# TensorE's overflow branch between the last down product and the last sums, and the squares in front of the hyena summed on four column tiles

## The chip, the cores and the metric

The kernel runs on one core of one Trainium2 chip. The metric is the device time of one execution in microseconds (us). A core has five engines with instruction streams of their own: TensorE (PE; its weight loads are shown apart as PEld), VectorE (DVE), ScalarE (ACT), GpSimd (POOL) and SyncE (SP), which issues nearly all the transfers here.

## The reference

Two layers over 256 tokens of width 1024. Layer 0 mixes with attention and a state-space model, layer 1 with a hyena (a gated long convolution). After each mixer stands a mixture of experts (MoE) with 64 experts, 6 for each token, and one shared expert.

```python
for li in range(2):
    h = modulate(rmsnorm(x), sh1, sc1)
    mix = even_mixer(h, ...) if li == 0 else hyena_mixer(h, ...)
    x = x + g1 * mix
    h = modulate(rmsnorm(x), sh2, sc2)
    x = x + g2 * moe(h, ...)        # routed experts (silu(h Wg) * (h Wu)) Wd, weighted, plus the shared one
```

`rmsnorm` divides each token by the root of the mean of its 1024 squares, plus 1e-6. Everything is float32.

## The kernel before

**Layout.** The residual `xT` lies with the width on partitions: 8 tiles (KD) of 128 rows by 256 tokens (L). Weights stream from HBM into a ring of 6 slots. The order of the work on each engine is written out by hand, one block per engine, and engines meet at semaphores (`wait_ge`, `then_inc`).

**MoE.** `moe_pe(li)` goes through 22 groups of two or three experts (NG). For a group it picks the tokens' rows, turns them, multiplies by gate and up, turns the hidden rows, multiplies by down (`down_of`, float32, 32 rows on each of four column tiles, two halves of 512 columns), and adds the rows of the group before to their tokens (`to_tokens`) in four accumulator banks. A float32 product is recorded as two matmuls and two weight loads. The last group has no group after it to hide in. There the down products are issued in two halves; VectorE copies the first half out of PSUM (L1995), ScalarE the second, and `last_to_tokens` adds both with 8 float32 products of 128x128 by 256 columns, in four pairs. Behind each pair VectorE updates two tiles of `xT` (L2042). Below, "the last sums" are these 8 products.

**Overflow.** An expert's slots hold 64 or fewer tokens. Should one have more, every engine runs a loop over the experts (`more`), up to four times nested. `most_tokens` loads the largest count from SBUF into a register (L352), and `overflow` compares it and branches (L356). With the inputs that are timed no expert overflows, so each engine jumps over its loop. TensorE's loop holds 32 products a level, in four levels. TensorE loads the register behind the last down product, in program order, and branches behind the last sums. [...]

**Between layers.** After layer 0's MoE come the norms in front of the hyena. ScalarE squares each updated tile (`square_as_added`). `token_norms` then lets TensorE sum the squares token by token: 16 products with the squares as weights (128x128) and one column of ones, then, once ScalarE has the root and VectorE its reciprocal (`rr`), 2 products that spread `rr` over the partitions. VectorE scales `xT` by them (L1656), ScalarE shifts, and the hyena's first projection `project(0)` starts. SyncE waits for all 8 tiles of layer 0's `xT` (`moe_x`) and then issues the hyena's constants and the first two halves of the modulation weights (`ada_w`), which VectorE and, after `project(0)`, `ada_chunk` on TensorE need. Layer 1 ends with its last sums, VectorE's 8 updates and four transfers of the output.

The helper `mm` is one line (L704), so nearly all of TensorE's rows carry that line; L428 is `ada_chunk`, L1323 is ScalarE's helper `f`, L472 is SyncE's helper `load`.

## Time and profile before

| | us |
|---|---|
| runs | 1472.62, 1475.84, 1475.30 |
| median of the three | 1475.3 |
| the profiled execution | 1474.18 |
| its span, first to last instruction | 1472.3 |
| TensorE busy with matmuls | 1311.8 (89% of the span) |
| VectorE / ScalarE busy | 631.6 / 296.9 |
| mean granted TensorE clock | 0.961 of full |

The profiled execution lies 1.1 us below the median, and its time is 1.9 us more than its span; what lies outside the span is not touched by the change. A row of the timeline gives start, duration, engine, line, operation, what is written and read, how many, and in brackets how long the engine stood idle before and what released it. PEldq, ACTq and so on are the engine's sequencer. The granted clock is given as a share of 2.4 GHz; 0.50 is 1.2 GHz.

### The profile page before, as it was taken

To read this page: it belongs to the slowest core of one execution; us is meant where nothing else is said; L and a number is where in the kernel's file an instruction comes from. 1 tells how busy PE (TensorE), PEld (TensorE's weight loads), DVE (VectorE), ACT (ScalarE), POOL (GpSimd) and SP (SyncE) were. 2 spreads that over 40 slices of the span, in tenths; PEclk is the share of its full clock that TensorE was granted. 3 is DMA by queue.
4 is the path that set the end of the run, shared out by engine and by line. 5 is a ranking of instruction groups with operands and counts; after the bars stand their busy time and mean duration, and the time that the engine had idled before them with its cause. 6 is when DMAs were issued, how large, how long until landed. Compare 5 with 4: busy or idle time off the path is not lost.

```text
span 1472.3 us, 21785 instructions
## 1 busy us (share of the span) xinstructions
PE 1311.8 (89%) x9040; PEld 684.9 (47%) x9040; DVE 631.6 (43%) x1165; ACT 296.9 (20%) x504; POOL 66.7 (5%) x116
## 2 busy tenths in 40 slices
PE   4998868999999879888898999989999978888888
PEld 1444325764444334344346766875444433333334
DVE  5997733254433222232234688654443222232232
ACT  3236322321111111111112113031111111111110
POOL 0000681000000000000000000000000000000000
PEclk9999889999999999999997999999999999999999
DMA  9672972958999999999999772575899999999996
GB/s 379 251 179 75 175 283 92 397 226 341 400 422 421 429 423 428 428 430 426 429 419 324 289 256 94 233 323 223 355 422 421 425 428 428 428 430 427 427 426 246
DMA packets 50583, 502.78 MB, mean 341 GB/s; under 512 B 9324, under 2 KB 16236, under 8 KB 19820
## 3 DMA queue, kind: packets, MB, share of 16 engines
q1 hardware_dynamic: 49932, 499.18, 85.1%
q8 instruction: 76, 1.25, 0.3%
q10 hardware_dynamic: 544, 2.10, 0.3%
q14 instruction: 31, 0.25, 0.0%
HBM read 496.57 MB, written 4.69 MB: 340 GB/s over the span
## 4 chain that ended last, share of the span: by engine, by line
PE 59%; DMA 32%; DVE 4%; issue 2%; ACT 1%; SPq 1%; DVEq 0%; ACTq 0%
PE ps L704 54%; DMA arena<-in_w_experts 28%; DMA arena<-in_ada_w 4%; PE ps L428 2%; PE ps L1011 2%; SPq L472 1%; ACT arena L1323 1%; DVE arena L1941 1%; PE ps L749 0%; DMA arena<-in_mcst 0%; DVE arena L1775 0%; DVE arena L1776 0%; PE ps L957 0%; DVE arena L1793 0%; DVE arena L1773 0%
## 5 line engine op out<-in xcount | busy, mean ns | idle before, releaser
L704 PE MATMUL ps<-arena 128*32 128x512 f32 (+13 forms) x8220 | 1227.0, 487 | 138.5 <-issue 52.3
L704 PEld LDWEIGHTS ps<-arena 128*32 128x32 f32 (+6 forms) x8220 | 622.9, 131 | 728.8 <-issue 589.7
L1323 ACT ACTIVATE arena<-ps 128x512 f32<-128x512 f32 (+7 forms) x304 | 168.0, 553 | 943.2 <-PE ps L704 799.2
L1982 DVE SCALAR_TENSOR_TENSOR arena<-arena,ps 128x256 f32<-128x256 f32 x44 | 21.2, 481 | 242.1 <-ACT arena L1323 242.1
L1323 ACT ACTIVATE arena<-arena 128x256 f32<-128x256 f32 (+7 forms) x140 | 91.6, 680 | 162.8 <-DVE arena L2002 58.6
L2000 DVE CAST arena<-ps 128x512 bf16<-128x512 f32 x42 | 29.1, 692 | 164.9 <-PE ps L704 164.9
L1937 DVE COPY arena<-ps 128x512 f32<-128x512 f32 x44 | 30.4, 692 | 135.5 <-PE ps L704 135.5
L1970 DVE TENSOR_TENSOR arena<-arena 128x1024 bf16<-128x1024 f32 x42 | 51.5, 1225 | 37.3 <-ACT arena L1323 37.0
L694 POOL MEMSET arena<- 128x1 f32 x2 | 0.2, 102 | 1206.1 <-PE ps L1011 1206.1
L1011 PE MATMUL ps<-arena 128*128 128x128 f32 x352 | 52.8, 273 | 0.0
L2002 DVE TENSOR_TENSOR arena<-ps,arena 128x1024 f32<-128x1024 f32 x42 | 51.4, 1224 | 1.8 <-DVE arena L2000 0.4
L428 PE MATMUL ps<-arena 128*24 128x512 f32 x256 | 35.0, 646 | 11.5 <-DMA arena<-in_ada_w 11.5
L1941 DVE COPY arena<-ps 128x512 f32<-128x512 f32 x44 | 30.4, 692 | 26.2 <-PE ps L1011 26.2
L1011 PEld LDWEIGHTS ps<-arena 128*128 128x128 f32 x352 | 41.4, 141 | 0.0
L1990 DVE COPY arena<-ps 128x256 f32<-128x256 f32 x44 | 18.6, 422 | 26.6 <-PE ps L1011 26.6
L1323 ACT ACTIVATE arena<-ps,arena 128x512 f32<-128x512 f32 (+3 forms) x29 | 16.9, 584 | 39.5 <-PE ps L704 21.9
L1323 ACT ACT_TABLE_LOAD x15 | 19.2, 1283 | 22.1 <-PE ps L704 10.0
L1793 DVE TENSOR_REDUCE arena<-ps 128x1 f32<-128x512 f32 x16 | 11.1, 692 | 28.2 <-PE ps L704 27.9
L2117 DVE SCALAR_TENSOR_TENSOR arena<-arena 128x512 f32<-128x512 f32 x28 | 21.1, 752 | 1.8 <-DMA arena<-in_ada_w 0.8
L428 PEld LDWEIGHTS ps<-arena 128*24 128x24 f32 x256 | 6.4, 104 | 30.5 <-DMA arena<-in_ada_w 16.8
L1978 DVE TENSOR_SCALAR arena<-arena 128x256 bf16<-128x256 f32 (+1 forms) x44 | 15.2, 346 | 0.1
L651 POOL TENSOR_TENSOR arena<-arena 128x64 f32<-128x64 f32 (+4 forms) x21 | 12.4, 592 | 60.2 <-ACT arena L1323 58.7
(226 smaller groups left out, 475.3 us busy)
## 6 DMA issues: line engine op xcount, KB each, us to landing
arena<-in_w_experts SPq DMA_DIRECT2D x76, 3072.0 KB, 20.8
arena<-in_w_experts SPq DMA_DIRECT2D x52, 2048.0 KB, 19.5
arena<-in_w_experts SPq DMA_DIRECT2D x52, 1024.0 KB, 18.9
arena<-in_ada_w SPq DMA_DIRECT2D x40, 1024.0 KB, 6.1
arena<-in_hy_w_in SPq DMA_DIRECT2D x6, 2048.0 KB, 11.2
arena<-in_ada_w SPq DMA_DIRECT2D x4, 2048.0 KB, 22.3
arena<-in_w_shared SPq DMA_DIRECT2D x2, 3072.0 KB, 10.5
arena<-in_hy_w_out SPq DMA_DIRECT2D x1, 4096.0 KB, 13.3
```

The source lines that it names most:

```text
L428: last = pe.matmul(ps[32 * k:32 * k + 2 * GROUP, 7, :], scz[:, 4 * half + k, a:a + 2 * GROUP], ada_half(i, half)[:, k], start=i == first a ...
L704: return pe.matmul(out, lhsT, rhs, start=start, stop=stop, skip_group_check=skip)
L1011: return mm(out, in_, one, True, True) if first else pe.transpose(out, in_, one)
L1323: return act.activation(out, in_, func, **kw)
L1937: dve.tensor_copy(picked[:, 512:], ps[:, DN + 1, :]).then_inc(sem("picked_dve"), 1)
L1941: dve.tensor_copy(xgT[:, 4:8].rearrange("p k t -> p (k t)"), ps[:, DN + 1, :]).then_inc(sem("xt_dve"), 1)
L1970: tt(yb[:, 2], yr, yb[:, 1], SU).then_inc(sem("y_dve"), 1)
L1982: stt(hh, sg, wtab[:, n:n + 1], ps[:, GU, FF:2 * FF], M, M).then_inc(sem("h_done"), 1)
L1990: dve.tensor_copy(hT2.rearrange("p f t -> p (f t)"), ps[:, HT, 0:2 * P]).then_inc(sem("hT_ready"), 1)
L2000: ch(dve.tensor_copy(yb[:, 0, 0:512], ps[:, DN, :]))
L2002: tt(yr, ps[:, DN:DN + 2, :].rearrange("p b n -> p (b n)"), yb[:, 0], SU).then_inc(sem("y_dve"), 1)
L2117: ins = ts(ada_sums[n], w, c, None, M) if half == 0 and k == 0 else stt(ada_sums[n], w, c, ada_sums[n], M, AD)
```

## The change

Three things, all of them on TensorE's path around the end of a MoE.

1. In both layers TensorE loads the overflow register before the last group's down products instead of behind them.
2. In both layers the jump over the overflow loop comes right behind the down products. The last sums stand twice in the program: inside the loop's branch, ahead of the loop, for the case of an overflow, and behind the jump, under a second comparison, for the case of none. The second is the one that runs.
3. In front of the hyena the squares are summed another way. For each tile one product with 32 columns of ones as weights and the tile's 256 tokens as moving columns adds into one of four column tiles (partitions 0 to 31, 32 to 63, ...), so 8 products with two rounds on each column tile. ScalarE copies this 128x256 from PSUM to SBUF (`parts`, in the place of the first square tile), two products with `parts` as weights and one column of ones sum over partitions and bring the tokens onto partitions, and the root divides by 32 times the width, since every sum then stands 32 times. The spreading of `rr` is as before. The other norms (`token_norms` in both MoEs) are as before too.

```diff
-        def overflow(eng, body, most, s=1):
+        def overflow(eng, body, most, s=1, before=None):
             with eng.If(most > s * S):
+                if before is not None:
+                    before()
                 with eng.Fori(0, NE) as i:
                     body(s, i)
...
                     if n == NG - 1:
+                        most = most_tokens(li, pe)
                         down_of(n, (0,)).then_inc(sem("dn_mm"), 1)
                         down_of(n, (1,)).then_inc(sem("dn_mm"), 1)
                         break
...
-                most = most_tokens(li, pe)
-                pe.wait_ge(sem("oh_ready"), (li + 1) * NG)
-                pe.wait_ge(sem("y_dve"), 2 * (li + 1) * NG)
-                last_to_tokens((0, 1)).then_inc(sem("sc_mm"), 1)
...
+                def last_sums():
+                    pe.wait_ge(sem("oh_ready"), (li + 1) * NG)
+                    pe.wait_ge(sem("y_dve"), 2 * (li + 1) * NG)
+                    last_to_tokens((0, 1)).then_inc(sem("sc_mm"), 1)
...
-                overflow(pe, more, most)
+                overflow(pe, more, most, before=last_sums)
+                with pe.If(most <= S):
+                    last_sums()
+                pe.nop()
...
-            token_norms(12, 0, 1)
+            for k in range(KD):
+                pe.wait_ge(sem("squared"), 12 + k + 1)
+                g = k % 4
+                last = mm(ps[32 * g:32 * g + 32, 0, 0:L], ones[:, 0:32], sqX[:, k], k < 4, k >= 4, skip=True)
+            last.then_inc(sem("norm_mm"), 1)
+            pe.wait_ge(sem("rms_ready"), 5)
+            for t in range(2):
+                last = mm(ps[:, 0, t:t + 1], parts[:, t * P:(t + 1) * P], ones[:, 0:1], t == 0, True, skip=True)
+            last.then_inc(sem("norm_mm"), 1)
+            spread_roots(0, 1)
             project(0)
...
-            ch.then(rms(0, 2, 6, "norm_mm", out=at(r_st, 2)), "rms_ready")
+            act.wait_ge(sem("norm_mm"), 6)
+            ch.then(f(parts, ps[:, 0, 0:L], ACT.Copy), "rms_ready")
+            ch.then(rms(0, 2, 7, "norm_mm", width=32 * D, out=at(r_st, 2)), "rms_ready")
```

`spread_roots` is the second half of the former `token_norms`, unchanged. The other lines of the diff renumber semaphore counts.

## Rows read from the trace of the kernel before

**Rows 1.** The page: the chain that ended last, shares of the span by engine.
```profile
PE 59%; DMA 32%; DVE 4%; issue 2%; ACT 1%; SPq 1%; DVEq 0%; ACTq 0%
```

**Rows 2.** Timeline around the end of layer 0, 774 to 802 us.
```profile
777.19 0.16 PEld L704 LDWEIGHTS ps<-arena 128*32 128x32 f32 x8 [0.21 <-DVE arena L1990]
...
780.76 3.32 PEld L704 LDWEIGHTS ps<-arena 128*128 128x128 f32 x16 [0.84 <-issue]
...
781.93 3.47 DVE L2042 SCALAR_TENSOR_TENSOR arena<-ps,arena 128x256 f32<-128x256 f32 x8 [1.99 <-PE ps L704]
...
783.48 2.65 ACT L1323 ACTIVATE arena<-arena 128x1 f32<-128x1 f32 x9
785.42 0.34 SPq L472 DMA_DIRECT2D arena<-in_hcst  x1
...
788.02 6.99 PE L704 MATMUL ps<-arena 128*128 128x1 f32 x32 [3.54 <-issue]
...
788.70 9.96 SPq L472 DMA_DIRECT2D arena<-in_hcst  x14
795.05 0.26 ACT L1323 ACTIVATE arena<-ps,arena 128x2 f32<-128x2 f32 x1 [8.92 <-PE ps L704]
...
798.12 4.18 PE L704 MATMUL ps<-arena 128*128 128x256 f32 x9 [1.34 <-ACT arena L1323]
```

**Rows 3.** Lines L352 and L356, 770 to 800 us: TensorE's sequencer.
```profile
L352 PEldq TENSOR_LOAD <-arena x1: 487/487/487, 778.1 to 778.1; - x1
...
L352 PEldq SEQ_ASSERT  x1: 28/28/28, 778.9 to 778.9; - x1
...
L356 PEldq COMPARE_BRANCH  x1: 6337/6337/6337, 781.6 to 781.6; - x1
```

**Rows 4.** DMA queues in 785 to 786 us: packets, MB, share.
```profile
q8 instruction: 1, 0.02, 7.5%
```

**Rows 5.** Stretches: PE, PEld, DVE, ACT, POOL busy; granted clock; DMA share; GB/s.
```profile
780.40:783.70 3.30, 3.30 (x19) 2.60 (x15) 1.77 (x5) 2.10 (x4) 0.00 (x0) 1.00 1.04 442
...
787.20:790.60 3.40, 2.58 (x12) 2.58 (x13) 0.00 (x0) 0.00 (x0) 0.00 (x0) 0.50 0.83 274
...
800.80:804.20 3.40, 3.40 (x9) 2.70 (x8) 3.22 (x6) 0.00 (x0) 0.00 (x0) 0.50 1.00 207
804.30:807.70 3.40, 3.40 (x17) 2.97 (x16) 2.40 (x5) 0.00 (x0) 0.00 (x0) 1.00 1.00 326
```

**Rows 6.** The same view around a wait for expert weights.
```profile
497.00:500.40 3.40, 0.33 (x4) 0.16 (x8) 2.24 (x3) 1.20 (x2) 0.00 (x0) 1.00 0.97 398
500.50:503.80 3.30, 3.30 (x20) 0.87 (x16) 0.61 (x2) 0.00 (x0) 0.00 (x0) 0.50 1.00 412
```

**Rows 7.** The DMA issue in 806 to 806.5 us: us to landing.
```profile
arena<-in_ada_w SPq DMA_DIRECT2D x1, 1024.0 KB, 5.2
```

**Rows 8.** The chain of work, at the end of `project(0)`.
```profile
815.22 1.85 PE ps L428 x16
```

**Rows 9.** Timeline around the end of layer 1, 1456 to 1473 us.
```profile
1460.13 0.16 PEld L704 LDWEIGHTS ps<-arena 128*32 128x32 f32 x8 [0.21 <-DVE arena L1990]
1460.58 0.13 PEld L704 LDWEIGHTS ps<-arena 128*32 128x32 f32 x4 [0.30 <-issue]
...
1463.70 3.32 PEld L704 LDWEIGHTS ps<-arena 128*128 128x128 f32 x16 [0.84 <-issue]
```

**Rows 10.** Lines L352 and L356, 1456 to 1473 us: TensorE's sequencer.
```profile
L352 PEldq TENSOR_LOAD <-arena x1: 321/321/321, 1461.0 to 1461.0; - x1
...
L352 PEldq SEQ_ASSERT  x1: 18/18/18, 1461.6 to 1461.6; - x1
...
L356 PEldq COMPARE_BRANCH  x1: 3405/3405/3405, 1464.6 to 1464.6; - x1
```

**Rows 11.** DMA queues in 1465 to 1466 us.
```profile
q8 instruction: 1, 0.02, 6.1%
```

**Rows 12.** DMA queues in 1462 to 1463 us.
```profile
q8 instruction: 1, 0.02, 6.2%
```

More of the change, by code:

```diff
@@ L186, in program @@
         rr = at(r_st + 2, 2)
+        parts = sqX[:, 0]
         stx = at(r_row + 512, 512)
@@ L718, in token_norms, with spread_roots @@
                 last.then_inc(sem("norm_mm"), 1)
+                spread_roots(bank, use)
+            def spread_roots(bank, use):
                 pe.wait_ge(sem("rr_ready"), use + 1)
@@ L1168, in moe_pe @@
                         find_tokens(n + 1)
-                most = most_tokens(li, pe)
-                pe.wait_ge(sem("oh_ready"), (li + 1) * NG)
-                pe.wait_ge(sem("y_dve"), 2 * (li + 1) * NG)
-                last_to_tokens((0, 1)).then_inc(sem("sc_mm"), 1)
-                last_to_tokens((2, 3)).then_inc(sem("sc_mm"), 1)
-                pe.wait_ge(sem("y_act"), 2 * (li + 1) * NG)
-                last_to_tokens((4, 5)).then_inc(sem("sc_mm"), 1)
-                last_to_tokens((6, 7)).then_inc(sem("sc_mm"), 1)
+                def last_sums():
+                    pe.wait_ge(sem("oh_ready"), (li + 1) * NG)
+                    pe.wait_ge(sem("y_dve"), 2 * (li + 1) * NG)
+                    last_to_tokens((0, 1)).then_inc(sem("sc_mm"), 1)
+                    last_to_tokens((2, 3)).then_inc(sem("sc_mm"), 1)
+                    pe.wait_ge(sem("y_act"), 2 * (li + 1) * NG)
+                    last_to_tokens((4, 5)).then_inc(sem("sc_mm"), 1)
+                    last_to_tokens((6, 7)).then_inc(sem("sc_mm"), 1)
                 def more(s, i):
@@ L1476, in moe_act @@
                 square_as_added("x_mixed", KD * li)
-                ch.then(rms((4, 0)[li], 2, 4 + 4 * li, "norm_mm", out=at(r_st, 2)), "rms_ready")
+                ch.then(rms((4, 0)[li], 2, 4 + 5 * li, "norm_mm", out=at(r_st, 2)), "rms_ready")
                 shifted(li, 2 * li, 3)
@@ L1651, in normed @@
                     ch(tt(folded, ident[:, 0:NE], ident[:, NE:P], AD))
-                dve.wait_ge(sem("rms_ready"), 4 + use)
+                dve.wait_ge(sem("rms_ready"), (4, 6, 7)[use])
                 ch.then(dve.reciprocal(rr, at(r_st, 2)), "rr_ready")
-                dve.wait_ge(sem("norm_mm"), 3 + 2 * (use + 1))
+                dve.wait_ge(sem("norm_mm"), (5, 8, 10)[use])
                 for k in range(KD):
```

## The prediction

> **What bounds the kernel now.** I read the page first: the chain that ended last runs through TensorE for 59% of the span and through transfers for 32% [rows 1]. The transfers on it are expert weights inside the MoEs; outside them TensorE's program order sets the pace. The change touches no expert weights, so I read next the two places it does touch, the ends of layer 0 and of layer 1, in the timeline, and beside them the rows of TensorE's sequencer, since the edit moves sequencer work and no arithmetic.
>
> At the end of layer 0 [rows 2] the down products' first weights load at 777.19, the last sums' at 780.76. VectorE's eight updates follow the sums from 781.93 to 785.40, ScalarE's squares end at 786.13, but TensorE starts the sums of squares only at 788.02, after 3.54 us in which no engine held it. The sequencer tells why [rows 3]: the register load begins at 778.1, behind the down products and 2.7 us ahead of the array, and costs nothing there. The branch begins at 781.6, once the last sums are handed over, and takes 6.34 us, until 787.96. TensorE goes on 0.06 us later. In layer 1 the same branch takes 3.41 us [rows 10], but nothing comes behind it.
>
> What the time is spent on: one packet of 16 KB on the instruction queue lies in the microsecond from 785, and one in the microsecond from 1465 [rows 4, 11]. In layer 0 that is over 3 us after the branch began, with the DMA engines full (share 1.04 [rows 5]); in layer 1 about 1 us after, with nearly nothing in flight. So the jump waits for its target's instructions, and the wait depends on the transfers ahead of them.
>
> [...]
>
> **Part 1, the register load in front.** It waits for the hidden rows like the down products did, and they now wait for it: 778.1 to 778.93, 0.8 us in layer 0 [rows 3], and 1461.03 to 1461.65, 0.6 us in layer 1 [rows 10]. Both lie on the path; nothing else of TensorE's is queued there.
>
> **Part 2, the branch in front of the last sums.** The sequencer handed over all down products by 778.1, 0.9 us after the first ran. Layer 0: 777.19 + 0.8 + 0.9 = 778.9 for the branch's start. Its duration I bound by 3.4 and 6.3 us, the two rows there are; in layer 0 the same transfers (the hyena's first projection weights) fill the queue at 779 as at 782, so I take 6.34: 785.25. The second comparison, the nop and two waits I put at 0.15, so the last sums begin at 785.4 instead of 780.76, **4.65 us later**. The copies by VectorE and ScalarE (done by 782.4) are covered.
>
> Layer 1: 1460.13 + 0.6 + 0.9 = 1461.65, + 3.41 = 1465.05, + 0.15 = 1465.2 instead of 1463.70 [rows 9], **1.5 us later**. There VectorE's updates start behind the first pair as in layer 0, and the output follows them, so this is lost one for one.
>
> **The clock.** The down products now end at 781.6 and TensorE stands until 785.4, 3.8 us. Before, the gap of 3.54 us ended with the granted clock at 0.50 from 787.2 on, and it stayed there to 804.2 through light work [rows 5]. A wait of 3.6 us for expert weights in the middle of dense products cost one stretch of 3.4 us at 0.50 [rows 6]. The sums are 16 records in 3.45 us at full clock. Bounds: nothing lost, or all of them at 1.2 GHz, 3.45 us. The second row is the nearer, since dense products follow: half of 3.4, **1.7 us**. In layer 1 the gap is 0.9 us and costs nothing.
>
> **Part 3, the squares.** Removed: 32 records with one column each, 7.0 us at 1.2 GHz [rows 2]. Put in: VectorE's last update now ends at 785.40 + 4.65 + 1.7 = 791.75; ScalarE's last square 0.4 later; that tile's product. Its shape has no row. A set of four column tiles with 512 columns takes 0.43 [rows 9], so a record with 256 takes 0.22, two of them 0.43, and behind them 0.3 until another engine reads (the first update starts 1.17 after the first sums' weights, of which four records are 0.86). The seven tiles before it are summed while VectorE and ScalarE work. The change of tile shape costs 0.1 (the sums' weights load 0.84 + 0.13 = 0.97 after those of the last set, whose two rounds take 0.86 [rows 2, 9]). ScalarE's copy of 128x256: 0.45, by its squares of that shape. The two products with `parts`: 4 records at 0.22 as at 1.2 GHz before, 0.87, and 0.15 behind. Together 0.4 + 0.75 + 0.1 + 0.45 + 1.0 = 2.7, so the root starts at 794.45 instead of 795.05: **0.6 us earlier**. (Without part 2 it would start near 791.)
>
> [...]
>
> `project(0)` ran its first 6.1 us at 0.50 (9 records in 3.4 us, against 17 after it [rows 5]), a loss of 3.1 us. It can come back whole or not at all. After the change light work and waits stand in front of it as before, so I count nothing back.
>
> **What SyncE's shift does.** All 8 updates release the hyena's constants and the modulation weights: issue 785.42 becomes 791.75, 6.35 later. SyncE needs 13.2 us to issue them (788.70 + 9.96 is the last) and the DMA engines are full through the whole stretch [rows 2, 5]. Behind them comes the half of `ada_w` issued at 806.4, landed at 811.6 [rows 7], which TensorE uses behind `project(0)`, in the run that starts at 815.22, second half 0.4 later [rows 8]. That is 4.0 us of cover. If all shifts by 6.35, TensorE waits until 818.0, 2.4 us later than it went on before. Against that, 1.5 to 2 us at the front of the burst went to the projection weights still in flight, which are through by then. I take 1.8 off: landed at 816.1, against use at 815.6 before. So the 0.6 us won is eaten and layer 0 ends **0.5 us later** than before. Bounds: 0.6 earlier, 2.4 later.
>
> From there to the end of the hyena TensorE is the chain, and layer 1's transfers are released by its work, so the difference carries through.
>
> **The sum.** 0.5 + 1.5 = 2.0 us more: 1474.18 becomes 1476.2 in the profiled execution, and 1475.3 + 2.0 = 1477.3 against the median, which lies 1.1 above the profiled one.
>
> **Rivals.** A change of 0.2%, 3 us, is about what a measurement of this kernel can tell from none.
>
> *Slower: the half clock holds through all the last sums.* The gap at the end of layer 0 before kept the clock low for 17 us. Then the sums take 6.9 us, SyncE shifts by 8.1, the modulation weights land at 817.9, and layer 0 ends 2.3 later. With 1.5 in layer 1 that is 3.8, 1479.1. A second fetch in layer 1 adds up to 1.1: there one more packet of instructions lies in the microsecond from 1462 [rows 12], just where the new branch asks for its own; TensorE's wait from branch to packet was about 1 us when nothing else was under way. 1480.2 then. It decides from the point where the sums run at 1.2 GHz for more than about 5 us. For: the 17 us row. Against: light work followed there, dense work here [rows 6]. Chance 0.25.
>
> *Faster: the fetch is short in layer 0.* With 3.41 as in layer 1 the branch ends at 782.3, the sums begin at 782.5, 1.7 later, the gap is 0.9 and the clock stays up. The root starts at 789.8, 5.2 earlier, SyncE shifts by 1.7, and the modulation weights, landed at 811.5, then set the pace: 4.1 earlier. With layer 1's loss that is 2.6 less: 1472.7. [...] Against: the DMA share at 780 to 784 was full. Chance 0.15.
>
> *The cover holds.* The modulation weights are in time and the clock either stays up during the sums (2.3 us earlier, then held at 814.5 by those weights: 1.1) or not (0.6 earlier). 1.5 - 1.1 to 1.5 - 0.6 is 0.4 to 0.9 more; with `project(0)` back at 2.4 GHz as well and no transfer in its way up to 2 less. 1473.3 to 1476.2, middle 1475.7. That is also where it comes out if the parts do nothing but cancel. Chance 0.15.
>
> *The forecast*, 1477.3, own range 1475 to 1479: 0.45.
>
> **How the numbers follow.** Under 1472.3 (faster by over 0.2%) lies a good half of the fast case and a tenth of the cover case: 0.10, and 0.02 for what I have not thought of. Over 1478.3: the slow case nearly whole, 0.24, and a sixth of the forecast, 0.07: 0.31. Within: 0.57. The range leaves out the lower half of the fast case and the end of the slow one: 1472.6 to 1480.6.
>
> **What the changed profile should show.** The register load ahead of the down products with their weights 0.6 to 0.8 us after VectorE's copy; the branch at about 778.9 and 1461.7, with 6 and 3.4 us, each before the last sums; the first sums' weights about 8 us after the hidden rows' copy in layer 0 and 5 in layer 1; granted clock 0.50 somewhere in layer 0's sums, at most half of them; 8 products on 128x32 between ScalarE's squares, a copy, 4 one-column records, the root some 2.7 us behind the last update; the constants' first issue 6 us later than before; and TensorE's wait in front of L428 behind `project(0)` put down to `ada_w`. I am wrong if the branch is much shorter under load, if TensorE's queue has drained before the branch can start, or if the modulation weights turn out to have had more cover than 4 us.

## The result, and the profile after

The changed kernel takes 1479.07 us (median of 14 runs, 1475.79 to 1484.41), the kernel before 1473.24 us on the same chip (14 runs, 1469.51 to 1475.95). The ratio is 1.0042, 95% interval 1.003 to 1.0053: slower by 4.4 to 7.8 us, some 6.2. I had forecast 1477.3 within 1472.6 to 1480.6, +2.0 us. The time lies inside the range and the sign is right, but the forecast had a third of the size, and I had held a difference within 0.2% for likelier than a loss beyond it. The profiled execution of the changed kernel took 1479.33 us.

The page's first line and its shares by engine, of the kernel after (before: [rows 1]):
```profile
span 1477.5 us, 21765 instructions
...
PE 60%; DMA 30%; DVE 5%; issue 2%; SPq 1%; ACT 1%; DVEq 0%; ACTq 0%
```
The shares hardly move; the place has to be looked up. In this kernel the product helper is L707 (before L704), the second comparison L1216, the modulation products L431 (L428), the updates L2064 (L2042), the load helper L475, ScalarE's helper L1343.

TensorE's sequencer, lines L353 and L357, in layer 0 (against [rows 3]) and layer 1 (against [rows 10]); columns as there:
```profile
L353 PEldq TENSOR_LOAD <-arena x1: 492/492/492, 778.8 to 778.8; - x1
...
L357 PEldq COMPARE_BRANCH  x1: 6290/6290/6290, 780.6 to 780.6; - x1
...
L357 PEldq COMPARE_BRANCH  x1: 3350/3350/3350, 1466.3 to 1466.3; - x1
```
The branch stands in front of the sums now and costs what it cost behind them, 6.29 us for 6.34 and 3.35 for 3.41. The price moved with the branch.

Timeline of the kernel after around the end of layer 0 (against [rows 2]):
```profile
779.65 0.17 PEld L707 LDWEIGHTS ps<-arena 128*32 128x32 f32 x8 [0.98 <-issue]
...
787.13 6.10 PEld L707 LDWEIGHTS ps<-arena 128*128 128x128 f32 x16 [4.74 <-issue]
787.17 8.52 PE L707 MATMUL ps<-arena 128*128 128x256 f32 x32 [3.86 <-issue]
...
792.66 1.89 DVE L2064 SCALAR_TENSOR_TENSOR arena<-ps,arena 128x256 f32<-128x256 f32 x4 [0.83 <-PE ps L707]
...
794.58 0.34 SPq L475 DMA_DIRECT2D arena<-in_hcst  x1
...
795.72 0.39 ACT L1343 ACTIVATE arena<-ps 128x256 f32<-128x256 f32 x1 [0.71 <-PE ps L707]
...
796.86 0.26 ACT L1343 ACTIVATE arena<-ps,arena 128x2 f32<-128x2 f32 x1 [0.76 <-PE ps L707]
799.42 6.89 PE L707 MATMUL ps<-arena 128*128 128x256 f32 x23 [1.34 <-ACT arena L1343]
```
To be seen: TensorE stands 3.86 us behind the down products, and then the 16 weight loads of the last sums take 6.10 us, where the same 16 took 3.32 in both layers of the kernel before [rows 2, 9]. The updates end at 794.55, the root starts 2.3 us behind them.

Stretches of the kernel after (columns of [rows 5]):
```profile
786.00:789.30 3.30, 2.13 (x5) 1.81 (x6) 0.05 (x1) 0.14 (x1) 0.00 (x0) 0.50 0.59 238
789.40:792.70 3.30, 3.30 (x9) 2.64 (x8) 1.64 (x5) 1.62 (x4) 0.00 (x0) 0.50 0.08 35
792.90:796.20 3.30, 2.82 (x21) 1.05 (x19) 1.52 (x4) 2.00 (x5) 0.00 (x0) 1.00 0.15 41
799.70:803.00 3.30, 3.30 (x9) 2.59 (x8) 3.12 (x10) 2.37 (x6) 0.00 (x0) 0.50 1.01 425
803.10:806.40 3.30, 3.30 (x17) 2.86 (x16) 2.09 (x3) 0.00 (x0) 0.00 (x0) 1.00 1.03 211
820.20:823.50 3.30, 3.30 (x12) 1.02 (x5) 2.96 (x7) 0.00 (x0) 0.00 (x0) 0.50 0.97 410
823.60:826.90 3.30, 3.30 (x9) 2.58 (x8) 2.09 (x7) 0.92 (x1) 0.00 (x0) 0.50 1.04 429
827.00:830.30 3.30, 3.30 (x17) 2.86 (x16) 2.77 (x5) 0.68 (x2) 0.00 (x0) 1.00 0.34 139
```
The granted clock is 0.50 at three places: in the sums (6.8 us), in the first 3.4 us of `project(0)`, and for 6.8 us in `project(1)`, behind a wait for the modulation weights that the kernel before did not have. That wait, in the timeline of 814 to 822 us and the DMA issue in 808.7 to 809.2 us (columns of [rows 7], where it took 5.2):
```profile
817.50 1.06 PE L431 MATMUL ps<-arena 128*24 128x512 f32 x8 [2.32 <-DMA arena<-in_ada_w]
819.91 1.79 PE L431 MATMUL ps<-arena 128*24 128x512 f32 x8 [1.35 <-DMA arena<-in_ada_w]
```
```profile
arena<-in_ada_w SPq DMA_DIRECT2D x1, 1024.0 KB, 11.1
```
And the end of layer 1 (against [rows 9]):
```profile
1465.39 0.17 PEld L707 LDWEIGHTS ps<-arena 128*32 128x32 f32 x8 [0.80 <-issue]
...
1469.92 3.32 PEld L707 LDWEIGHTS ps<-arena 128*128 128x128 f32 x16 [1.79 <-issue]
1471.09 3.46 DVE L2064 SCALAR_TENSOR_TENSOR arena<-ps,arena 128x256 f32<-128x256 f32 x8 [2.95 <-PE ps L707]
```
Layer 0's last hidden rows are copied between 775.2 and 783.3 us in executions whose program is nearly the same until then, so I count from one event, the end of VectorE's copy of the last hidden rows in each layer (777.06 and 1460.00 before, 778.76 and 1464.68 after), and read the same events in the timeline of every kernel. All in us; "wait" is the start of the second half of the modulation products; "p1" is VectorE's start on the result of `project(1)`; "L1" is the end of layer 1's last update behind layer 1's copy. "Sum" is p1 and L1, each less that of the kernel before. The last column is (ratio - 1) times 1473.2, from all timed runs. changed_again is a second execution of the changed kernel; the other names are explained with the experiments below.

| kernel | branch in layer 0, 1 | last update ends | wait | p1 | L1 | sum | by the medians |
|---|---|---|---|---|---|---|---|
| before | 6.34, 3.41 | 8.33 | 38.54 | 56.07 | 8.33 | 0 | 0 |
| after | 6.29, 3.35 | 15.79 | 41.15 | 61.55 | 9.88 | +7.0 | +6.2 |
| squares_alone | 6.26, 3.64 | 8.33 | 34.08 | 51.28 | 8.33 | -4.8 | -2.7 |
| branch_alone | 6.30, 3.61 | 15.69 | 40.98 | 58.10 | 10.16 | +3.9 | +3.7 |
| filled_gap | 6.17, 3.84 | 13.74 | 38.81 | 55.94 | 12.36 | +3.9 | +4.1 |
| filled_layer0 | 6.49, 3.35 | 14.06 | 39.39 | 56.51 | 9.88 | +2.0 | +5.7 |
| changed_again | 6.21, 4.62 | 15.64 | 40.71 | 61.10 | 12.84 | +9.5 | one run |
| weights_sooner | 6.15, 3.77 | 14.25 | 36.33 | 53.87 | 10.29 | -0.2 | +2.9 |
| one_level | 0.39, 0.35 | 9.10 | 34.06 | 54.45 | 8.94 | -1.0 | -3.1 |
| flat_loop | 0.38, 0.34 | 8.33 | 32.53 | 49.65 | 8.33 | -6.4 | -2.5 |
| flat_sooner | 0.38, 0.34 | 8.33 | 29.61 | 48.99 | 8.33 | -7.1 | -2.2 |
| flat_spread | 0.38, 0.34 | 8.33 | 29.62 | 47.15 | 8.33 | -8.9 | -6.2 |
| flat_spread_fill | 0.38, 0.34 | 8.33 | 29.43 | 46.55 | 8.33 | -9.5 | -5.7 |

The local sum, of one execution each, has the sign of the timed difference in all rows with a timed ratio but that of weights_sooner, where it is near nothing. The two are 0.2 to 2.1 us apart in five rows and up to 4.9 in the others, so the table ranks the kernels and doesn't replace their times.

### The profile page after: what moved, and what is told of

Its sections match the earlier page's. It is cut to its first block, busy times and chain, and to the rows that moved or that the text cites. A ratio compares the mean times of both kernels' runs of the same rounds, so it can differ in the third digit from the quotient of the medians.

```text
span 1477.5 us, 21765 instructions
## 1 busy us (share of the span) xinstructions
PE 1309.8 (89%) x9028; PEld 682.6 (46%) x9028; DVE 629.9 (43%) x1165; ACT 298.2 (20%) x505; POOL 67.0 (5%) x116
## 4 chain that ended last, share of the span: by engine, by line
PE 60%; DMA 30%; DVE 5%; issue 2%; SPq 1%; ACT 1%; DVEq 0%; ACTq 0%
PE ps L707 55%; DMA arena<-in_w_experts 25%; DMA arena<-in_ada_w 5%; PE ps L431 2%; PE ps L1017 2%; SPq L475 1%; DVE arena L1963 1%; ACT arena L1343 1%; PE ps L755 0%; PE ps L963 0%; DVE arena L1797 0%; DVE arena L1798 0%; DMA arena<-in_mcst 0%; DVE arena L2064 0%; DVE arena L1815 0%
## 5 line engine op out<-in xcount | busy, mean ns | idle before, releaser
L707 PE MATMUL ps<-arena 128*32 128x512 f32 (+12 forms) x8208 | 1223.1, 488 | 145.7 <-issue 53.9
L707 PEld LDWEIGHTS ps<-arena 128*32 128x32 f32 (+6 forms) x8208 | 619.7, 131 | 736.0 <-issue 589.5
L1343 ACT ACTIVATE arena<-ps 128x512 f32<-128x512 f32 (+7 forms) x305 | 168.5, 552 | 952.0 <-PE ps L707 808.9
L1343 ACT ACTIVATE arena<-arena 128x256 f32<-128x256 f32 (+7 forms) x140 | 92.4, 681 | 166.5 <-DVE arena L2024 58.6
L431 PE MATMUL ps<-arena 128*24 128x512 f32 x256 | 36.2, 665 | 12.8 <-DMA arena<-in_ada_w 12.8
L1343 ACT ACTIVATE arena<-ps,arena 128x512 f32<-128x512 f32 (+3 forms) x29 | 17.0, 585 | 31.3 <-DVE arena L1816 16.9
L431 PEld LDWEIGHTS ps<-arena 128*24 128x24 f32 x256 | 6.4, 105 | 32.0 <-issue 16.1
```

The source lines that it names most:

```text
L431: last = pe.matmul(ps[32 * k:32 * k + 2 * GROUP, 7, :], scz[:, 4 * half + k, a:a + 2 * GROUP], ada_half(i, half)[:, k], start=i == first a ...
L707: return pe.matmul(out, lhsT, rhs, start=start, stop=stop, skip_group_check=skip)
L1343: return act.activation(out, in_, func, **kw)
```

## Experiments: the parts apart

My theory: the change loses because the fetch behind the branch moves onto the chain, with its clock and the transfers behind it. The rival: the squares on four tiles cost more than they save. Two kernels split it.

**squares_alone** is the kernel before with part 3 alone:
```
-            token_norms(12, 0, 1)
+            for k in range(KD):
+                pe.wait_ge(sem("squared"), 12 + k + 1)
+                g = k % 4
+                last = mm(ps[32 * g:32 * g + 32, 0, 0:L], ones[:, 0:32], sqX[:, k], k < 4, k >= 4, skip=True)
```


> Part 3 of the change alone: the squares in front of the hyena on four column tiles; register load and branch stand as before. If the loss of the whole change comes from the branch's new place: the branch again starts behind the last sums and holds TensorE until some 11 us after the hidden rows' copy, the root starts 13.7 us behind that copy instead of 18.0, SyncE's constants are issued as early as before, and the kernel is 3 to 4 us faster than before (ratio 0.997 to 0.998). Rival, that the squares' new form itself costs: the root is no earlier and the ratio is 1.000 or above. Rival, that the modulation weights have no cover left: the root is 4 us earlier, TensorE then waits 2 us or more for them behind the first projection, and the ratio is 0.999.

Measured: 1470.68 us (12 runs), ratio 0.9982 (0.9968 to 0.9995). Its timeline, from the fetch's end on (against [rows 2]):
```profile
788.47 1.76 PE L707 MATMUL ps<-arena 128*32 128x256 f32 x16 [3.46 <-issue]
...
790.71 1.01 PE L707 MATMUL ps<-arena 128*128 128x1 f32 x4 [0.48 <-ACT arena L1339]
...
794.89 16.07 PE L707 MATMUL ps<-arena 128*128 128x256 f32 x64 [1.33 <-ACT arena L1339]
810.90 1.92 PE L431 MATMUL ps<-arena 128*24 128x512 f32 x16
```
The 16 records of the new form take 1.76 us where 32 one-column records took 6.99 at the same clock. VectorE's reciprocal behind the root starts at 14.52 instead of 18.28, and the modulation weights are there in time, since SyncE's order starts where it did. Part 3 is a gain; the rival falls.

**branch_alone** is the kernel before with parts 1 and 2:
```
-                overflow(pe, more, most)
+                overflow(pe, more, most, before=last_sums)
+                with pe.If(most <= S):
+                    last_sums()
+                pe.nop()
```


> Parts 1 and 2 alone: register load and branch in front of the last sums in both layers; the norm in front of the hyena as before. If the parts add up: the sums start 4.7 us later in layer 0 and 1.5 us later in layer 1, the norm's 32 records then run behind them instead of behind the branch, so the root comes 5 to 7 us later than before by the sums at 1.2 GHz and the squares waiting for the updates, the modulation weights are late too, and the kernel is 8 to 10 us slower (ratio 1.0055 to 1.007). Rival, that the stall only changes place: ratio 1.001, the 1.5 us of layer 1.

Measured: 1477.28 us (12 runs), ratio 1.0025 (1.0007 to 1.0044): less than I expected. Its timeline:
```profile
785.93 10.62 PE L706 MATMUL ps<-arena 128*128 128x256 f32 x48 [3.94 <-issue]
...
799.67 16.64 PE L706 MATMUL ps<-arena 128*128 128x256 f32 x64 [1.34 <-ACT arena L1329]
...
818.44 1.06 PE L430 MATMUL ps<-arena 128*24 128x512 f32 x8 [1.14 <-DMA arena<-in_ada_w]
```
My miss: I priced the one-column sums as if they would still come in one block behind the updates. With the fetch ahead of the sums they run between the squares, and the reciprocal is reached at 19.43, 3.7 us behind the last update instead of 10.0. So once the branch is in front, part 3 has 1.0 us left to win (18.39), not 3.8. That is one reason why the parts don't add: 0.25% and -0.18% would make 0.07%, and the whole change has 0.42% (0.3 to 0.53). The other is the wait: here TensorE waits 1.14 us for the weights and the clock stays up behind it; after the full change it waits 2.32 and 1.35 us, and 6.8 us behind it run at a granted clock of 0.50. The weights land at nearly the same time in both (the second half of the modulation products starts at 40.98 and 41.15), so what part 3 wins ahead of them only lengthens the wait. With the clock that falls in it, p1 comes 3.5 us later than here, 61.55 against 58.10. So in these two profiles part 3, a gain by itself, costs time once the weights are late. By the timed runs this is less firm: the 0.35% by which the parts miss the whole are not far above the 0.26% or so that the three intervals together leave open.

## Experiments: what the branch pays

**one_level** has one level of the overflow loop in TensorE's program instead of four (levels 2 to 4 are left out, so an expert with more than 128 tokens would be computed only in part; none here has as many):
```
-                if s < L // S:
+                if s < (1 if eng is short_loop[0] else L // S):
```


> [...] If the branch's time is the fetch of a target that is not there: with the shorter jump the target lies in what is already fetched or being fetched, the branch takes 0.05 to 0.1 us, or about 1 to 3 us where a fetch is under way, the last sums follow the down products directly, and the kernel is 2 to 4 us faster than before (ratio 0.997 to 0.9985). Rival, that a branch on TensorE costs this by itself, whatever its distance (the queue must run empty, for instance): still 6.3 and 3.4 us, ratio 1.004.

Measured: 1470.91 us (10 runs), ratio 0.9979 (0.9965 to 0.9993). TensorE's branches (min/median/max in ns):
```profile
L359 PEldq COMPARE_BRANCH  x2: 348/367/386, 777.0 to 1455.9; - x2
```
The jump over a quarter of the code costs 0.39 and 0.35 us, more than the 0.05 to 0.1 us that I had expected for a target at hand, but none of the long price. So the long price is not a branch's as such; it hangs on the distance. No packet on an instruction queue starts from 3 us ahead of layer 0's short branch to 1 us behind it, and in layer 1 none starts during it; each long jump has one of 16 KB on q8 under way.

**idle_queue** is the changed kernel with the hyena's projection weights loaded behind the last updates instead of ahead of the last down product, so that nothing lies in the queues when TensorE jumps:
```
+                if li == 0:
+                    sp.wait_ge(sem("moe_x"), KD)
+                    for n in range(3):
+                        load(hyw[:, n], A["hy_w_in"][HYP[n]], f"hyw_in{n}")
```


> The changed kernel, but the three 2 MB loads of the hyena's first projection weights are issued behind layer 0's last updates, so that hardly a transfer is in flight while the branch fetches. If the fetch waits behind these transfers: layer 0's branch takes 3.3 to 3.7 us, as layer 1's, instead of 6.3. Rival, that layer 0's branch is long for another reason (its distance, its place in the program): still 6.3. The projection then waits for its weights, so the whole is some 10 us slower, which says nothing.

Measured: 1490.12 us in a single run (the weights come late, as meant). The branch of layer 0:
```profile
L357 PEldq COMPARE_BRANCH  x1: 3753/3753/3753, 779.3 to 779.3; - x1
```
3.75 us instead of 6.29, with a DMA share of 0.03 while it lasted. The packet of instructions now lies in the microsecond from 780, 1.0 us behind the branch's start; in the kernel before [rows 4] and the changed one it comes 3.7 us behind it:
```profile
q8 instruction: 1, 0.02, 8.6%
```
So of layer 0's price some 2.5 us are the transfers ahead of the fetch, and 3.3 to 3.8 are there at a DMA share of 0.02 to 0.40 over the branch, as in layer 1. The packet shows where they go: in every profile with the long jump, in both layers, the branch ends 2.3 to 2.7 us behind the start of a packet, and what varies is the time until the packet starts, 0.9 to 1.5 us at such shares and 3.7 to 4.0 us at those of 0.83 to 1.00 in layer 0. The one exception is layer 1 of changed_again, below. The rival that gave layer 0 a short fetch was not borne out: in none of the eight profiles with the long jump and the weights in flight was it under 6.15 us.

**flat_loop**: part 3, with the order of the kernel before, and TensorE's four levels written as one loop over all levels (nothing left out):
```
-                if s < L // S:
-                    overflow(eng, body, most, s + 1)
+                if flat:
+                    with eng.Fori(0, NE * (L // S)) as i:
+                        body(1, i)
```


> The squares alone, with TensorE's register load and branch where they stood before, and TensorE's overflow loop written once, over all four levels (256 rounds), instead of four times; the other engines then go through all four levels once an expert overflows. It serves every case that the kernel before serves. The branch takes 0.4 us instead of 6.3 and 3.4; in layer 0 the root starts about 11 us behind the hidden rows' copy, 3.5 us earlier than with the squares alone, but the modulation weights then hold TensorE until some 33.5 us behind that copy, so of the 3.5 us only about 1 is left: ratio 0.997 to 0.998. Rival, that the transfers come early enough: ratio 0.9955.

Measured: 1471.24 us (11 runs), ratio 0.9983 (0.9968 to 0.9999). Its branch, and TensorE's timeline:
```profile
L357 PEldq COMPARE_BRANCH  x2: 340/361/382, 780.6 to 1457.1; - x2
```
```profile
775.82 9.92 PE L710 MATMUL ps<-arena 128*128 128x256 bf16 x66
...
789.48 15.77 PE L710 MATMUL ps<-arena 128*128 128x256 f32 x64 [1.34 <-ACT arena L1342]
806.12 1.06 PE L434 MATMUL ps<-arena 128*24 128x512 f32 x8 [0.88 <-DMA arena<-in_ada_w]
808.53 1.06 PE L434 MATMUL ps<-arena 128*24 128x512 f32 x8 [1.35 <-DMA arena<-in_ada_w]
```
TensorE runs through from the down products to the sums of squares. The projection begins 7.6 us sooner behind the copy than before, and by the medians it is no faster than squares_alone: now the weights are late again, from the other side. Locally 1.6 us are left of it against squares_alone; the medians don't tell these apart.

## Experiments: the clock

**filled_gap** is the changed kernel with four products behind the last down products, into a bank nobody reads then, to run while the branch waits:
```
                         down_of(n, (1,)).then_inc(sem("dn_mm"), 1)
+                        for _ in range(4):
+                            mm(ps[:, GU, :], ones, rows_of[:, 0, 0:512], True, True)
```


> The changed kernel with four idle products (ones by 512 columns of rows no longer needed, into a free bank; 8 records of 0.43 us) queued behind the down products in both layers, so that the array works while the sequencer stands at the branch. If the granted clock is what doubles the last sums of layer 0: they take 3.3 us for 16 weight loads instead of 6.1, the last update of layer 0 ends 2.6 to 3.0 us earlier, SyncE issues as much earlier, and the kernel gains 3 to 5 us on the changed one (ratio to before about 1.001). Rival, that the sums are slow for another reason (VectorE, bank conflicts): still 6.1 us, ratio 1.004. The branch keeps its 6.3 and 3.4 us in both.

Measured: 1477.09 us (10 runs), ratio 1.0028 (1.0008 to 1.0047). Stretch and weight loads of the last sums in layer 0:
```profile
786.50:789.90 3.40, 3.38 (x16) 2.95 (x16) 2.24 (x6) 1.62 (x4) 0.00 (x0) 1.00 0.36 147
```
```profile
786.49 3.32 PEld L707 LDWEIGHTS ps<-arena 128*128 128x128 f32 x16 [1.77 <-issue]
```
With the gap cut to 1 us the clock stays at 1.00 and the sums take 3.32 us. So the 6.10 were the clock's, and the clock's fall followed the gap: 2.8 us. The updates end 2.05 us sooner, not 2.8, as the fillers stood in front of the branch, which began 0.9 later. In layer 1 the same fillers only stand in the way: its last update ends at 12.36 instead of 9.88. I had expected a ratio of about 1.001; the measured one is above it and, by the intervals, not to be told from the changed kernel's 1.0042.

**filled_layer0** has them in layer 0 alone (`if li == 0:`).

> filled_gap with the four idle products in layer 0 only. There they ended ahead of the last sums; in layer 1, where the branch is short, they stood in the sums' way (updates ended 12.4 us behind the copy instead of 9.9). So layer 1 should be back at 9.9, and the ratio to before 1.001 against 1.0028 with both and 1.004 with none. Rival, that the fill in layer 0 brings nothing that lasts, because the modulation weights set the pace: 1.002 to 1.003.

Measured: 1478.18 us (12 runs, 1471.49 to 1489.01), ratio 1.0039 (1.0019 to 1.0058). I had expected 1.001. The place itself behaved as expected: updates end at 14.06, p1 at 56.51, L1 at 9.88, and its profiled execution takes 695.5 us from the copy to its end against 695.2 before. The timed runs don't show it. The intervals of this kernel, of filled_gap and of the change overlap, so the run is inconclusive on the total. Its profiled execution, 1478.09 us, lies near its median, and of the 4 us that it has over that of the kernel before 3.7 lie ahead of layer 0's copy (780.76 against 777.06), where its program is nearly the same. From that copy to layer 1's last update it takes only 1.3 us more (682.68 + 9.88 against 682.94 + 8.33). Whether the 3.7 us are chance or belong to the kernel, one profile doesn't show; two executions of the changed kernel lie 2.4 us apart there.

**changed_again** is the changed kernel once more, to see how firm its times are.

> The changed kernel once more, for a second profile: is its path the same each time? If the clock in the last sums of layer 0 depends only on the gap ahead of them, the granted clock is 0.50 in them again; the stretch may last 3.4 us instead of 6.8, in which case the last update ends some 1.5 us sooner behind the hidden rows' copy (14.3 instead of 15.8), as it did with the weights sooner. The 2.4 us wait for the modulation weights behind the first projection and the half clock behind it should be there again.

Measured: 1485.08 us in one run, above each of the 14 (up to 1484.41). Layer 0 repeats (last update at 15.64, p1 at 61.1). Layer 1 does not:
```profile
L357 PEldq COMPARE_BRANCH  x1: 4624/4624/4624, 1469.1 to 1469.1; - x1
```
```profile
1474.02 5.38 PE L707 MATMUL ps<-arena 128*128 128x256 f32 x16 [2.19 <-issue]
```
```profile
1474.00:1477.40 3.40, 3.38 (x8) 2.69 (x9) 0.88 (x2) 0.00 (x0) 0.00 (x0) 0.53 0.02 5
```
Here the branch took 1.3 us longer, the gap grew to 2.2, and the sums began at half clock: the last update ends at 12.84, 3.0 later than in the other execution of the same code. Two packets of instructions lie where the other profiles have one, between 1469.5 and 1470.5 us; they overlap, and the later one took 1.90 us instead of 0.9 to 1.2:
```profile
q8 instruction: 2, 0.03, 19.2%
```
The packets don't say whose they are, so that a second fetch got in the way is likely but not shown. The step in layer 1 is 1.5 us or 4.5.

## Experiments: the modulation weights

**weights_sooner** is the changed kernel with the half of `ada_w` that TensorE waits for issued ahead of the last 12 loads of constants, which are used later (their waits move to a semaphore of their own):
```
+            ada_load(LATER + 1)
             for name, width in (("decay", HYW), ("fc", P), ("fs", P)):
-                load_by_parity(HC[name], name, width)
+                load_by_parity(HC[name], name, width, "toep_in")
```


> The changed kernel, but SyncE issues the modulation weights that TensorE needs behind the first projection ahead of the last 12 hyena constants (decay, fc, fs), which are needed much later. If the remaining loss of the change in layer 0 comes from these weights landing late, and from the clock falling in the wait for them: the 2.4 us wait in front of the second half is gone, the second projection runs at 2.4 GHz, it ends some 58 us behind the hidden rows' copy of layer 0 instead of 61.5, and the ratio to before is 1.001 to 1.002 instead of 1.004. Rival, that the transfers have nothing to do with it: the wait stays or another takes its place, ratio 1.004.

Measured: 1475.56 us (11 runs), ratio 1.0020 (1.0007 to 1.0034). Timeline, and the stretch behind the modulation products:
```profile
796.85 16.84 PE L709 MATMUL ps<-arena 128*128 128x256 f32 x64 [1.34 <-ACT arena L1346]
813.62 1.92 PE L431 MATMUL ps<-arena 128*24 128x512 f32 x16
```
```profile
817.10:820.40 3.30, 3.30 (x17) 2.89 (x16) 3.08 (x7) 0.00 (x0) 0.00 (x0) 1.00 0.96 412
```
Both waits are gone, and so is the half clock behind them. By the ratios half of the loss is gone with them: 0.20% is left of 0.42%; the two intervals just overlap. In the profiled execution the last sums also had only 3.4 us at half clock (last update at 14.25 instead of 15.79), so its row in the table flatters it.

**flat_sooner** is flat_loop with the same order.

> flat_loop, and the modulation weights ahead of the last 12 hyena constants. If the weights were what held flat_loop: TensorE goes on behind the first projection without a wait, the clock stays up in the second, and the kernel is 2 to 4 us faster than flat_loop (ratio to before 0.995 to 0.9965). Rival, that VectorE, which has to use up the halves before they are loaded anew, is the limit: no difference to flat_loop.

Measured: 1471.39 us (12 runs), ratio 0.9985 (0.9972 to 0.9998), not to be told from flat_loop. That is what its rival said. TensorE no longer waits (the modulation products run as 16 in one piece from 809.80), and ScalarE has copied the result of `project(1)` at 47.1, but VectorE, which had waited 3.33 us for the next set of modulation weights, now behind more transfers, is free for it only at 48.99 (flat_loop: 49.65). A later wait of VectorE for such weights is 4.72 us long instead of 3.46, and the mixer (its end taken as the first update of `xT` behind it) ends 176.0 us behind the copy of layer 0's last hidden rows instead of 174.1.

**flat_spread** moves the 12 loads behind that next set too:
```
             for n in range(3, 6):
...
+                if n == 3:
+                    for name, width in (("decay", HYW), ("fc", P), ("fs", P)):
+                        load_by_parity(HC[name], name, width, "toep_in")
```


> flat_sooner, but the last 12 hyena constants are issued still later, behind the third set of modulation weights. In flat_sooner VectorE waited for that set, and the 7 us that the first two projections had won were 4.4 at the end of the mixer. If this wait took them: the mixer of layer 1 ends 174 us or less behind the hidden rows' copy of layer 0 (176 in flat_sooner, 180.4 before), ratio 0.9955 to 0.997. Rival, that other waits of the hyena take their place: 0.998 as with the squares alone.

Measured: 1466.31 us (5 runs, 1464.75 to 1472.26), ratio 0.9958 (0.9943 to 0.9973). This version beats both kernels, by 6 us (4 to 8) the one before, and by its ratio and the change's by 12 the changed one. TensorE's timeline:
```profile
796.72 15.77 PE L713 MATMUL ps<-arena 128*128 128x256 f32 x64 [1.34 <-ACT arena L1346]
812.42 1.92 PE L434 MATMUL ps<-arena 128*24 128x512 f32 x16
814.27 6.04 PE L713 MATMUL ps<-arena 33*64 33x256 f32 x26
```
Neither the modulation products nor what follows them waits: p1 comes at 47.15, 8.9 us sooner than before, the mixer ends at 173.3.

**flat_spread_fill** adds one idle product ahead of the spreading of `rr` and one behind it, where TensorE waits for the root and for the scaled rows, to keep the clock:
```
+            mm(ps[:, 6, 0:L], ones, at(r_cst, L), True, True)
...
+            mm(ps[:, 6, :], ones, at(r_cst, 512), True, True)
```

> flat_spread with two idle products, 256 and 512 columns, in the light stretch between the squares and the first projection, so that the array works while ScalarE and VectorE make root and reciprocal. If they keep the clock at 2.4 GHz, the first projection loses nothing (in flat_loop 3.4 us of it ran at 1.2 GHz) and ends 1.5 us sooner. Rival, that they are too light for that: the clock falls as in flat_loop and the kernel is 0.3 us slower than flat_spread.

Measured: 1466.73 us (12 runs), ratio 0.9961 (0.9943 to 0.9978), the same. The granted clock stays at 1.00 through `project(0)`, which takes 14.08 us instead of 15.77:
```profile
791.53 14.08 PE L713 MATMUL ps<-arena 128*128 128x256 f32 x64 [0.48 <-ACT arena L1348]
...
807.49 1.06 PE L434 MATMUL ps<-arena 128*24 128x512 f32 x8 [0.88 <-DMA arena<-in_ada_w]
```
But TensorE then waits 0.88 us for the weights, which it did not in flat_spread: p1 gains 0.6 of the 1.7 us, and the total nothing that can be measured.

## Why the prediction was right, and where it was wrong

**The number lies in the range partly by luck.** I added to the median of three runs, 1475.3; fourteen give 1473.24. From there the same sum makes 1475.2, the same range 1470.5 to 1478.5, and the measured 1479.07 lies outside. What was right is the mechanism of the branch and the sign; the size was not, and the terms that failed follow.

**The branch's price moves with it.** Right: 6.29 and 3.35 us, in front of the sums. In layer 0 the sums' weights load 8.37 us behind the copy instead of 3.70, 4.67 later for a predicted 4.65; in layer 1 5.25 instead of 3.70, 1.55 for 1.5. The load in front costs 0.8 and 0.6 us, as costed.

**The clock term was mis-sized.** I took 1.7 us for the sums at half clock, from a wait for expert weights after which 3.4 us ran at a granted clock of 0.50 [rows 6]. Here 6.8 us did: the 16 loads took 6.10 us, 2.8 more than 3.32 (filled_gap shows that this is the clock's doing). In idle_queue, with the same edit and a gap of 1.32 us, the clock stayed up too. The last update ends 7.46 us later than before, not 6.35. The true value lay between my term and the bound of 3.45, and it was the slower rival's mechanism.

**The squares.** The chain behind the last update was right in size: 2.3 us measured for 2.7. The root starts 0.1 us later than before (18.10 against 17.99), where I had 0.6 earlier; 1.1 of that is the clock term, 0.4 came back. `project(0)` gave some back, which I had put at nothing: 3.4 us at half clock instead of 6.2 [rows 5], and 15.77 us in all instead of 17.10. It starts 20.63 behind the copy instead of 21.03.

**The modulation weights failed me most.** I let their landing come 6.35 less 1.8 us later, against 4.0 us of cover: 0.5 late. They landed 41.1 us behind the copy against 34.5 [rows 7], 6.6 later. Of the updates' 7.46 us only 0.9 were absorbed, not 1.8. So 1.1 of the clock and 0.9 of the discount make the 0.5 into 2.5, and 2.6 is measured (41.15 against 38.54). The cover of 4.0 us was right.

**What I did not have at all.** The wait itself let the clock fall. From the second half of the modulation products to p1 it takes 20.40 us after and 17.53 before, 2.9 more, with 6.8 us at 0.50 in the stretches above. I had written that TensorE would wait there, and had charged the wait without what follows it, although I charged just that behind the other gap. weights_sooner shows it by its absence.

So layer 0 costs 5.5 us at p1 instead of 0.5. **The difference carries through the hyena only in part**, where I had said it would whole. Of the 5.5 us, 3.0 are left at layer 1's copy (685.92 from copy to copy against 682.94). TensorE holds the 5.5 up to the hyena's last products, which start 146.97 behind the copy before and 152.42 after. There two things give some 2.5 back. The kernel before runs the first 3.4 us of these products at a granted clock of 0.50 and the changed one doesn't, although both wait 1.45 us ahead of them, for ScalarE (before, then after, columns of [rows 5]):
```profile
924.00:927.40 3.40, 3.37 (x9) 2.75 (x10) 3.30 (x4) 0.12 (x1) 0.00 (x0) 0.54 0.00 0
```
```profile
931.20:934.60 3.40, 3.40 (x16) 2.99 (x17) 3.30 (x4) 0.07 (x1) 0.00 (x0) 1.00 0.00 0
```
That is 1.5 us. The fall is there in nine of the thirteen profiles of the table and missing in both of the changed kernel, in squares_alone and in one_level; these four gain 1.6 to 2.5 us on the kernel before between p1 and layer 1's copy, the others 1.0 at most. And TensorE's wait for layer 1's MoE constants (`in_mcst`) is 1.54 us instead of 2.63, 1.1 more. This second part doesn't belong to the change: in changed_again the wait is 2.76. In the kernels with the flat loop and moved loads the difference changes the other way, by up to 3.5 us (flat_sooner).

Layer 1 then adds 1.55 us in this execution and 4.5 in the other. Behind the last update the profiled execution of the kernel before took 3.96 us to its end and that of the changed one 2.95 (squares_alone 3.71, all the others 2.9 to 3.3), so that the output follows the updates one for one was right only to within 1 us. In all the two profiled spans differ by 5.2 us: 1.7 ahead of layer 0's copy, 3.0 from copy to copy, 1.55 to the last update, less 1.0 behind it.

**The rivals.** The slower one, at 3.8 to 4.9 us more, is nearest to what happened: half clock through the sums, and the second fetch of layer 1 at times longer (changed_again). It too lacked the clock behind the wait. The faster one fell with the fetch, never under 6.15 us in layer 0 with the weights in flight; what it says of a short fetch is borne out by idle_queue: with 3.75 us the gap is 1.32, the clock stays up, and the updates end 2.2 us later than before, where it had 1.7 for a branch of 3.41. And one_level, with 0.39 us in the same place, gains 0.21%. The cover did not hold.

**Open.** Why filled_layer0's total does not follow its layer 0. Why squares_alone and flat_loop, 4.8 and 6.4 us sooner at p1 and still 6.9 and 6.4 from copy to copy, differ in the medians by 2.7 and 2.5 only, and by no more than their intervals from each other. Their profiled executions lie 3.1 and 5.6 us below their medians, so one profile each is too few to say what the typical one looks like. What makes the clock fall behind the same wait of 1.45 us in some executions and not in others. And how often layer 1 of the changed kernel falls into its longer form.

## What to carry to other kernels

The jump over the long code cost its fetch wherever it stood here (6.29 us for 6.34 in layer 0, 3.35 for 3.41 in layer 1), so put such a jump where the engine's next work is not wanted yet, or make the code that it jumps over short: one flat loop took 6.3 us down to 0.4. When you cost a delay, add to it the clock behind a gap that it opens (2.8 us here behind one of 3.86), and the transfers that it releases late (6.6 us here), and then ask again whether these open a gap of their own (here 2.32 and 1.35 us, with 6.8 us at a granted clock of 0.50 behind them). A gain in front of a burst of loads was kept here only once the loads stood in the order of their use: flat_loop gained 0.17%, with the first weights moved ahead 0.15%, and with the constants behind the next set too 0.42%. The intervals of the first and the last overlap by a little (0.9968 and 0.9973). And take the baseline from more than three runs when the forecast is 2 us: here their median was 2.1 us off.

## What the runs showed of the hardware

- A taken branch of TensorE's sequencer over the long overflow code cost 3.33 to 3.84 us with the DMA engines lightly used (share 0.02 to 0.40 while it lasted), 6.15 to 6.49 us with them busy (share 0.83 to 1.00), and 4.62 us once in layer 1 (share 0.05); over a quarter of the code, or the flat loop, 0.34 to 0.39 us. The not taken comparison at L1216 took 0.08 to 0.09 us.
- The long branch ended 2.3 to 2.7 us behind the start of a 16 KB packet on the instruction queue, which came 0.9 to 1.5 us after the branch began at the low shares and 3.7 to 4.0 us after at the high ones (idle_queue, layer 0: 1.0). Layer 1 of changed_again is outside this: packets 0.5 and 1.0 us after the branch began, its end 3.7 us behind the second.
- Gaps of 3.7 to 3.9 us in TensorE's work were followed by 3.4 to 6.8 us at a granted clock of 0.50 even where dense products came behind them. So were pairs of waits around 8 modulation products: 2.32 and 1.35 us (the changed kernel), 2.04 and 1.34 (changed_again), 1.86 and 1.35 (one_level), each by 6.8 us. By none were those of 1.21 and 1.34 (filled_layer0), 0.70 and 1.35 (filled_gap) and 0.88 and 1.35 (flat_loop), and branch_alone's one of 1.14. In layer 1 a gap of 0.9 us left the clock alone and one of 2.2 us did not.
- The same wait of 1.45 us ahead of the hyena's last products was followed by a granted clock of 0.50 in the kernel before (3.4 us) and not in the changed one.
- Keeping the granted clock at 1.00 through `project(0)` shortened it from 15.77 to 14.08 us (flat_spread, flat_spread_fill) and moved the wait to a transfer (0.88 us).
- In the kernel before, float32 products of 128x256 that follow one another start 0.215 us apart at a granted clock of 1.00 and 0.427 at 0.50, bf16 ones 0.108 at 1.00 (medians). The profile gives the clock as a share alone; 2.4 GHz for 1.00 and 1.2 for 0.50 are an estimate from the bf16 figure, 2.4 columns per ns, counted as one a cycle.
